# Squares of queries and keys split into two rounded parts, and the projected input's tiles one quad later

## The diff under test

Each square is rounded on VectorE, and the remainder is formed there too; two fp32r products with a rounded block of ones replace the one fp32 product. The new step `split` stands in the list right after the step that makes the square and its neighbours, ahead of the next tile's product. The projected input's tiles begin in quad 3 instead of 2, and `gated` of quad 2 moves from the end of quad 2 into quad 3, in both SwiGLU blocks.

```diff
-E_QUAD = 2
+E_QUAD = 3
...
-    plan = [win(0, "k"), win(0, "v"), ("qks", 0, "k", 0), win(0, "q", 0), ("norm", 3)]
+    plan = [win(0, "k"), win(0, "v"), split(0, "k"), ("qks", 0, "k", 0), win(0, "q", 0), split(0, "q", 0), ("norm", 3)]
...
         plan += [("qks", 0, "q", j)] if j < HPK else [("vt", 0)] if j == HPK else []
         plan += [("tile", 3, k) for k in range(sum(tiles[:j]), sum(tiles[:j + 1])) if k <= KT]
+        if step[2] in "qk":
+            plan.append(split(*step[1:]))
...
         plan.append(fill[u])
+        if fill[u][2] == "q":
+            plan.append(split(*fill[u][1:]))
...
+        qb_lo = [place("qb_lo0", (P, HALF), qb_at, F32R), place("qb_lo1", (P, HALF), g0_at[0], F32R)]
+        qb_hi = [place(f"qb_hi{i}", (P, HALF), cb + 40 * KB + 2 * KB * i, F32R) for i in (0, 1)]
...
-                    pe.wait_ge(qk_square, i + 1)
+                    pe.wait_ge(block_made, 1)
+                    pe.wait_ge(qk_split, i + 1)
                     wait_sum_bank(step)
-                    pe.matmul(sum_bank[:, :], blockones, qb[i % 2][:, :], start=True, stop=True).then_inc(qk_sum, 1)
+                    pe.matmul(sum_bank[:, :], block_r[:, :], qb_hi[i % 2][:, :], start=True, stop=False)
+                    pe.matmul(sum_bank[:, :], block_r[:, :], qb_lo[i % 2][:, :], start=False, stop=True).then_inc(qk_sum, 1)
...
+            act.wait_ge(const_in, 16)
+            act.activation(block_r[:, :], blockones, ACT.Copy).then_inc(block_made, 1)
...
                 else:
                     mix_acts(ph, 0)
+                if q == 3:
+
+                    gated(ph, 2)
                 for x in todo[3:7]:
...
                 make_c12(ph, q)
-                gated(ph, q)
+                if q > 2:
+                    gated(ph, q)
...
+                elif kind == "split":
+                    j = QKS_AT[step[1:]]
+
+                    dve.wait_ge(qk_square, j + 1)
+                    if j == 0:
+                        dve.wait_ge(squares_added, acc_count(3, KT - 1))
+                    if j >= 2:
+                        dve.wait_ge(qk_sum, j - 1)
+                    dve.tensor_copy(qb_hi[j % 2][:, :], qb[j % 2][:, :]).then_inc(qk_rounded, 1)
+                    dve.wait_ge(qk_rounded, j + 1)
+                    dve.tensor_tensor(qb_lo[j % 2][:, :], qb[j % 2][:, :], plain(qb_hi[j % 2][:, :]), ALU.subtract).then_inc(qk_split, 1)
```

More of the change, by code:

```diff
@@ L141, in win, with split @@
         return ("win", a, what, i)
-    plan = [win(0, "k"), win(0, "v"), ("qks", 0, "k", 0), win(0, "q", 0), ("norm", 3)]
+    def split(a, what, i=0):
+        return ("split", a, what, i)
+    plan = [win(0, "k"), win(0, "v"), split(0, "k"), ("qks", 0, "k", 0), win(0, "q", 0), split(0, "q", 0), ("norm", 3)]
     def pooling(u):
@@ L287, in program @@
         rel_sb = keep("rel_sb", (N_BUCKETS + 1, N_Q_HEADS))
+        block_r = place("block_r", (P, P), extra_at + 2 * KB, F32R)
         x_sb = place("x_sb", (P, KT, SEQ), r0)
@@ L497, in program @@
         qk_square, qk_sum, qk_std, qk_normed = sem("qk_square"), sem("qk_sum"), sem("qk_std"), sem("qk_normed")
+        block_made, qk_rounded, qk_split = sem("block_made"), sem("qk_rounded"), sem("qk_split")
         v_turned, v_copied = sem("v_turned"), sem("v_copied")
```

## What the kernel has to compute

```python
for i in range(DEPTH):
    x = x + MACARON_WEIGHT * swiglu(rms_norm(x, ffn1_norm[i]), ffn1_w_gu[i], ffn1_w_down[i])
    h = rms_norm(x, mix_norm[i])
    proj = h @ w_in[i]
    q, k, v, u = jnp.split(proj, [...], axis=-1)
    q = rms_norm(q.reshape(B, S, N_Q_HEADS, HEAD_DIM), q_norm[i])
    k = rms_norm(k.reshape(B, S, N_KV_HEADS, HEAD_DIM), k_norm[i])
    v = v.reshape(B, S, N_KV_HEADS, HEAD_DIM)
    a = sliding_window_attention(q, k, v, rel_bias, sinks[i])
    m = multiscale_pool(u, pool_w[i], pool_scale[i])
    x = x + jnp.concatenate([a, m], axis=-1) @ w_out[i]
    x = x + MACARON_WEIGHT * swiglu(rms_norm(x, ffn2_norm[i]), ffn2_w_gu[i], ffn2_w_down[i])
    gate = jax.nn.sigmoid(rms_norm(x, ple_norm[i]) @ ple_w_gate[i] + ple_b_gate[i])
    e = rms_norm(p[i] @ ple_w_proj[i], ple_post_norm[i])
    x = x + gate * e
```

## The kernel as it stood

| | before |
|---|---|
| time, median of 3 (us) | 1678.43 (1677.42 to 1679.4) |
| profiled execution: time, span (us) | 1678.14, 1676.3 |
| busy: PE / DVE / ACT / POOL (us) | 1655.1 / 1211.2 / 680.3 / 295.9 |
| granted TensorE clock, mean | 0.998 |
| chain of waits: PE / DVE / ACT | 87% / 5% / 1% |
| waits of PE: DVE `pj_lo`, ACT `p` (`copy_p1`), DVE `probs`, ACT `qb` (us) | 9.5, 3.3, 1.6, 0.7 |

### Its profile

How to read it: one execution, slowest core, us unless ns; L and a number is a source line. 1 busy time by engine, 2 the same in 40 slices (tenths; PEclk the granted TensorE clock), 3 DMA queues, 4 the chain that set the end, 5 groups by cost and what they waited for, 6 DMA issues and landing times.

```text
span 1676.3 us, 20571 instructions
## 1 busy us (share of the span) xinstructions
PE 1655.1 (99%) x7378; PEld 1347.0 (80%) x7378; DVE 1211.2 (72%) x1800; ACT 680.3 (41%) x1111; POOL 295.9 (18%) x333
## 2 busy tenths in 40 slices
PE   7999999999999999999999999999999999999998
PEld 5878888888888887777777888888888888888887
DVE  6988888787755678578785698777867754666763
ACT  7533343333334444336654343333332334434431
POOL 0022333333200000025140003232343200000000
PEclk9999999999999999999999999999999999999999
DMA  9148777787669765353346416667554349876465
GB/s 319 41 172 316 277 273 267 270 286 263 222 222 364 236 198 175 104 172 126 107 151 210 136 38 221 250 247 255 195 190 187 131 155 327 287 253 190 153 217 176
DMA packets 135241, 351.12 MB, mean 209 GB/s; under 512 B 12603, under 2 KB 54244, under 8 KB 126820
## 3 DMA queue, kind: packets, MB, share of 16 engines
q1 hardware_dynamic: 119160, 297.59, 51.8%
q0 software_dynamic: 12672, 46.14, 8.0%
q10 hardware_dynamic: 3308, 6.08, 1.0%
HBM read 245.42 MB, written 105.92 MB: 210 GB/s over the span
## 4 chain that ended last, share of the span: by engine, by line
PE 87%; DVE 5%; ACT 1%; issue 1%; DMA 1%; SPq 0%; ACTq 0%; DVEq 0%
PE bank L880 28%; PE bank L882 28%; PE bank L881 28%; DVE dn_lo L1763 1%; PE bank L1131 1%; PE bank L1143 1%; PE bank L1090 1%; DVE hn L1546 1%; ACT dn_hi L1282 1%; DVE x_sb L1766 1%; PE bank L1111 1%; DMA e_acc<-e_dram 0%; DMA d_f<-wdc 0%; DVE rstd L1539 0%; DVE h_lo L1552 0%
## 5 line engine op out<-in xcount | busy, mean ns | idle before, releaser
L880 PE MATMUL bank<-h_hi,t_hi 128*128 128x512 f32 x704 | 275.9, 392 | 3.3 <-ACT p L1265 3.3
L1763 DVE TENSOR_TENSOR dn_lo<-d_f,dn_hi 128x1024 fp32r<-128x1024 f32 x154 | 185.2, 1220 | 124.6 <-ACT dn_hi L1282 124.0
L882 PE MATMUL bank<-h_hi,t_lo 128*128 128x512 f32 x704 | 274.9, 390 | 0.0
L881 PE MATMUL bank<-h_lo,t_hi 128*128 128x512 f32 x704 | 274.8, 390 | 0.0
L880 PE MATMUL bank<-dn_hi 128*128 128x512 f32 x616 | 241.2, 392 | 0.9 <-DVE dn_lo L1763 0.9
L881 PE MATMUL bank<-dn_lo,dn_hi 128*128 128x512 f32 x616 | 239.7, 389 | 0.0
L882 PE MATMUL bank<-dn_hi,dn_lo 128*128 128x512 f32 x616 | 239.7, 389 | 0.0
L1282 ACT ACTIVATE dn_hi<-d_f 128x1024 fp32r<-128x1024 f32 x154 | 160.3, 1056 | 162.3 <-DMA d_f<-in_wd 87.5
L861 POOL TENSOR_TENSOR wdr<-wdr 128x256 f32<-128x256 f32 x176 | 175.1, 995 | 237.9 <-DMA wdr<-in_wd 227.5
L880 PE MATMUL bank<-c_hi,t_hi 128*128 128x512 f32 x544 | 211.8, 389 | 0.0
L882 PE MATMUL bank<-c_hi,t_lo 128*128 128x512 f32 x544 | 211.6, 389 | 0.0
(11 more groups left out here) (159 smaller groups left out, 2407.7 us busy)
## 6 DMA issues: line engine op xcount, KB each, us to landing
raw<-in_gu SPq DMA_DIRECT2D x44, 1024.0 KB, 4.9
d_f<-actc SPq DMA_DIRECT2D x154, 256.0 KB, 3.3
actc<-acts SPq DMA_DIRECT2D x20, 1792.0 KB, 7.0
w_hi<-hl SPq DMA_DIRECT2D x52, 512.0 KB, 4.3
w_lo<-hl SPq DMA_DIRECT2D x52, 512.0 KB, 5.2
wdr<-in_wd POOLq DMA_DIRECT2D x44, 512.0 KB, 5.1
wdc<-wdr POOLq DMA_DIRECT2D x44, 512.0 KB, 3.8
d_f<-wdc SPq DMA_DIRECT2D x88, 256.0 KB, 3.3
```

Of the source, the lines that this page charges most:

```text
L880: pe.matmul(ps, whi, vhi, start=first, stop=False, skip_group_check=onto)
L881: pe.matmul(ps, whi, vlo, start=False, stop=False, skip_group_check=onto)
L882: return pe.matmul(ps, wlo, vhi, start=False, stop=last, skip_group_check=onto)
L1763: dve.tensor_tensor(dn_lo[slot][:, :], d_f[slot][:, :], plain(dn_hi[slot][:, :]), ALU.subtract).then_inc(dn_split, 1)
```

## A guess before measuring

The prediction took TensorE, busy 1655.1 of 1676.3 us, to bound the kernel. Its terms, -6.0 - 4.0 + 5.1 + 3.1 = -1.8 us, gave 1676.6 us, range 1670.5 to 1682.

## On the chip

Change in run time: +0.3%.

The changed kernel takes 1683.41 us (median of 11, 1681.76 to 1685.12) against 1678.11 us before (11 runs): a ratio of 1.003, 95% interval 1.0022 to 1.0039. It is slower by 0.3%, outside the range that was given.

The account below looks back on a forecast made before the run.

Parts of the forecast that it names:

- The hole in the first SwiGLU block: At 112.11 us, TensorE's 3.29 us idle and the slow clock behind it cost 6.0 us, all expected back.
- ScalarE's late tile: At 112.11 us ScalarE got its first tile after waiting 11.93 us, with TensorE's needed copy of P1 queued behind.
- VectorE's wait for the store of the activations: In the first SwiGLU block, VectorE would no longer be held by that store; no separate size given.
- The sums on TensorE: In the mixer, two fp32r products take 0.62 us for 1.02, so ten sums save 4.0 us.
- The waits of the first half: In the mixer, splits behind the previous tile's reciprocal make TensorE wait 1.5, 1.5 and 2.2 us, 5.1 in all.
- the terms of its round: First half: sum to root, root, reciprocal and scaling, norm passes, split make 7.4 to 8.1 us against TensorE's 5.9.
- The second half: In the mixer's second half, the sums wait 3.1 us more in all.
- the keys' sum: In the mixer's second half, this sum waits 1.1 us more.
- each of four tiles: In the mixer's second half, four query tiles wait about 0.5 us each.
- The way named for the other side: New mixer waits make the clock fall twice, 2.7 us each: 1682 us; slower by over 0.2% had chance 0.21.

## Afterwards

### Why the prediction was wrong

The main cause of the outcome: the cast and the subtract that split each square lie on VectorE in the path of the sums, and with the waits and the slow stretches that they bring they cost 14.4 us in the mixer. Without them, with everything else of the change in place, the kernel took 1669.06 us for 1683.41. That is more than the 6.4 us that the two moves (the projected input's tiles one quad later, and `gated` of quad 2 in quad 3) give and the 2.6 us that the two rounded products save; together the three make up, to 0.1 us, the 5.3 us by which the kernel came out slower. The forecast was 1.8 us faster, so the miss is 7.1 us.

**The hole in the first SwiGLU block, forecast at -6.0 us: right.** TensorE had stood idle for 3.29 us there and then run at the lower clock. The two moves alone took 1671.65 us for 1678.07, 6.4 us less. The prediction let ScalarE's late tile carry the hole and named VectorE's wait for the store of the activations only beside it. Both were needed: with the tiles alone the time was 1675.91 us, as TensorE met VectorE's delay at 118 us instead, for 2.44 us.

**The sums on TensorE, forecast at -4.0 us: too much.** The saving per sum was about right, 0.45 us for 0.40: the first half of the mixer, with five sums, fell from 54.96 to 52.72 us when the split was left out. In the second half only 0.7 us came of the other five, since TensorE does not set its length.

**The waits of the first half, forecast at 1.5, 1.5 and 2.2 us: right.** (As written the terms of its round add up to 7.3 us and not 7.4, and the three waits to 5.2 and not 5.1; nothing hangs on it.) They were 1.39, 1.25 and 1.85 us, each ending as VectorE's subtract ended behind the previous tile's reciprocal of 3.35 us. What the sum left out is the clock: behind the 1.85 us it fell, and nine products took 3.64 us (720.85 to 724.49) for 2.04 at 0.227 us each, a loss of 1.6 us. With the split moved ahead of the reciprocal in this half, waits and slow stretch went, and the time fell to 1677.70 us.

**The second half, forecast at 3.1 us of waits: the step that failed, and the largest part of the miss.** The prediction priced the keys' sum at 1.1 us and each of four tiles at about 0.5, as if part of the split were hidden behind TensorE's own work; it gave no working for the 0.5, and it took TensorE, busy for 1655.1 of 1676.3 us, as what bounds the kernel. The runs showed VectorE's chain setting the pace: the half takes 89.65 us with the split and 81.97 without, 7.7 us more. The two engines were in step before (TensorE idle for 2.0 of the 95 us from 735 to 830), so what was added to VectorE's chain went into the time. Waits of 3.1 us less the 2.0 that five sums should have saved make +1.1 us for this half; measured were +7.0 (89.65 for 82.65 with the two moves alone), 5.9 of the 7.1 us missed. The first half missed by another 1.6 (4.7 us for 3.1), about what its slow stretch cost, and the moves gave 0.4 us more than forecast.

It was not the slow clock: with TensorE kept busy through the waits by products that nobody reads its clock stayed full, and the half still took 89.64 us. A round of that chain runs on VectorE through reciprocal and scaling to the work on the next scores, which TensorE already has ready, and on ScalarE through exponentials and root to the next reciprocal; between the exponentials and the root ScalarE loads another table (1.28 us at 811.04 in the trace of the changed kernel). A cast and subtract put behind the reciprocal lengthen that round by what they take: from 10.14 us before to 11.20 in one round, and by 0.7 to 1.3 us in each of the first four stretches of the half against the kernel without the split. The fifth grew by 2.95 us; the subtract in it took 1.66 us for 0.69, and why is open. Whether the split would cost less at another place in this half was not tried.

That an exponential and a square root lie in different table sets, so that ScalarE has to load a table between them, is stated in the Trainium skill, "ScalarE: Activation LUTs", section "Table sets: the hidden batching unit", and its section "What ACT_TABLE_LOAD costs" counts about 1283 ns for the load and about 1380 ns for a drain in every switch. The trace agrees on the load with 1.28 us, but shows no time for a drain: from the end of the exponentials to the start of the root pass 1.31 us (811.03 to 812.34).

The way named for the other side, that the clock falls twice behind the new waits at 2.7 us each and the time comes to 1682 us, came about in part: in the profiled execution it fell three times. That its 1682 us lies near the 1683.41 measured is luck, since the price was mis-stated. Where VectorE sets the pace a slower TensorE only waits less: with six of its waits filled by extra products and no fall of the clock the time was still 1681.93 us, 1.5 us less than with three falls.

### What to carry to other kernels

A TensorE that is 99% busy can still be in step with another engine's chain. Before work is put on that engine, measure the chain's round (here reciprocal to reciprocal, 10.14 us) and look for the place where the engine idles: in the first half of the mixer the same casts and subtracts cost 0.6 us ahead of the reciprocal and 7.0 us behind it (53.36 and 59.67 us for 52.72 without them). Price each part of a change by itself: here a gain of 6.4 us hid in a kernel that came out 5.3 us slower. A hole can have two causes in line, and taking the first away shows the second.

### What the runs showed of the hardware

The granted clock fell after shorter idle times than the 3.29 us for which TensorE stood in the kernel before. It went to 0.50 of full speed, the lower of the two levels (1.2 for 2.4 GHz), behind waits of TensorE of 1.85, 1.94 and 3.05 us in the changed kernel, 2.88 us in the one with extra products ahead of five sums, and 2.44 us in the kernel before with only the tiles moved. Behind waits of 1.25, 1.39 and 1.50 us (the last in the kernel with the split ahead of the reciprocal) the products kept their 0.39 us. This is read from one execution of each kernel; over the eleven of the changed kernel the mean granted clock ran from 0.995, in the profiled one, to 0.999, so it did not fall alike in all of them.

At the lower level products of 512 columns start 0.427 us apart (808.15 to 811.14 us in the changed kernel, seven steps), for 0.227 at the higher. The Trainium skill, "TensorE: Matmul & The Clock Gate", section "Wait — 56ns, not 53.3ns?", gives 426.7 ns for that spacing while the clock is low; the trace agrees. For the full clock it gives 215.7 ns, which the fp32r products of these runs do not reach.
